# Token rows fetched by an indirect DMA and transposed, in place of products with the selection matrix

## The edit

The router part copies the token rows to SBUF unsplit (`rows_out`) and GpSimd writes them to DRAM (`toks`). For each item a small product with `sel` gives each slot its gate and its token number; VectorE turns the number into an integer offset, GpSimd starts an indirect DMA that fetches the 128 rows into `rows_in`, and TensorE transposes them in eight steps. An empty slot has token number 0. The product (`find`) and the DMA of the next item stand after block j = 4, the transposes ahead of block j = 10. `selt` is made by VectorE from the token numbers with a comparison, in place of two transposes of `sel` and a copy.

```diff
         @block.gpsimd
+            def fetch(i):
+                pool.wait_ge(next_done, i + 1)
+                pool.sem_inc(fetch_due, 1)
+                nc.gpsimd.indirect_dma_start(rows_in[:, :], None, toks[:, :],
+                                             bass.IndirectOffsetOnAxis(tokens_at[:, 0:1], 0)).then_inc(row_in, 16)
+
+            for b in range(4):
+                t, at = b % 2, slice((b // 2) * 512, (b // 2) * 512 + 512)
+                pool.wait_ge(row_done, b + 1)
+                nc.gpsimd.dma_start(toks[t * P:(t + 1) * P, at], rows_out[:, t, at]).then_inc(row_out, 16)
+            pool.wait_ge(row_out, 4 * 16)
+            fetch(0)
+            n = n_items(pool)
+            with pool.Fori(0, n, 1) as i:
+                fetch(i + 1)
         @block.scalar
-                    nc.scalar.copy(hth[:, b % 2, (b // 2) * 512:(b // 2) * 512 + 512], TOK[b][:, :]).then_inc(tokh_done, 1)
+                    nc.scalar.copy(rows_out[:, b % 2, (b // 2) * 512:(b // 2) * 512 + 512],
+                                   TOK[b][:, :]).then_inc(row_done, 1)
             def rows(i):
                 act.wait_ge(gath_done, i + 1)
-                nc.scalar.copy(slot_gate, pb[2][:, 0:1])
...
-                        if j == 10:
+                        if j == 9:
                             rows(i + 1)
-                        if j == 1:
-                            act.wait_ge(str_done, i + 1)
-                            nc.scalar.copy(selt[:, :], pb[3][:, 0:T]).then_inc(st_done, 1)
         @block.vector
-            def tokens():
-                for b in range(4):
-                    dve.wait_ge(tokh_done, b + 1)
-                    at = slice((b // 2) * 512, (b // 2) * 512 + 512)
-                    nc.vector.tensor_tensor(htl[:, b % 2, at], TOK[b][:, :], hth[:, b % 2, at].bitcast(F32),
-                                            ALU.subtract).then_inc(tokl_done, 1)
...
                 pick(0)
+                spots(0)
+                take_gates(0)
...
+            def spots(i):
+                dve.wait_ge(found, i + 1)
+                dve.wait_ge(st_done, i + 1)
+                nc.vector.tensor_copy(tokens_at[:, :], pb[2][:, 1:2])
+                nc.vector.tensor_copy(small[:, 177:179], pb[2][:, 0:2]).then_inc(next_done, 1)
+
+            def take_gates(i):
+                dve.wait_ge(next_done, i + 1)
+                dve.wait_ge(f32_done, i * 4 + FF)
+                nc.vector.tensor_copy(slot_gate, next_gate).then_inc(gate_done, 1)
+
+            def place(i):
+                dve.wait_ge(next_done, i + 1)
+                nc.vector.tensor_scalar(selt[:, :], token_no, next_token, None, ALU.is_equal).then_inc(st_done, 1)
...
+                        if j == 2:
+                            place(i)
+                            pick(i + 1)
...
-                        if j == 9:
-                            dve.wait_ge(str_done, i + 1)
-                            pick(i + 1)
-                        if j == 10:
-                            rows(i + 1)
...
+                        if j == 4:
+                            spots(i + 1)
+                        if j == 9:
+                            take_gates(i + 1)
+                            rows(i + 1)
         @block.tensor
+            def find(i):
+                pe.wait_ge(chosen, i * 2 + 2)
+                for t in range(TT):
...
+                    ins = mm(pb[2][:, 0:2], sel[:, t, :], pair, start=t == 0, stop=t == TT - 1)
+                ins.then_inc(found, 1)
+
             def gather(i):
+                pe.wait_ge(row_in, i * 16 + 16)
                 for c in range(KC):
-                    dst = pb[c // 4][:, (c % 4) * P:(c % 4 + 1) * P]
-                    for t in range(TT):
-                        mm(dst, hth[:, t, c * P:(c + 1) * P], sel[:, t, :], start=t == 0, stop=False)
-                        mm(dst, htl[:, t, c * P:(c + 1) * P], sel[:, t, :], start=False, stop=t == TT - 1)
-                for t in range(TT):
...
-                    ins = mm(pb[2][:, 0:1], sel[:, t, :].bitcast(F32), gate, start=t == 0, stop=t == TT - 1)
+                    ins = nc.tensor.transpose(pb[c // 4][:, (c % 4) * P:(c % 4 + 1) * P], rows_in[:, c * P:(c + 1) * P],
+                                              ident)
                 ins.then_inc(gath_done, 1)
             def moe():
                 route()
-                pe.wait_ge(tokl_done, 4)
-                pe.wait_ge(chosen, 2)
+                pe.wait_ge(row_done, 4)
+                find(0)
                 gather(0)
...
+                        if j == 10:
+                            gather(i + 1)
                         if j == 11:
                             turn(i, 3)
-                            pe.wait_ge(chosen, i * 2 + 4)
-                            pe.wait_ge(x_acc, i * 4 + 4)
-                            gather(i + 1)
...
                         if j == 1:
                             scatter(i)
-                            for t in range(TT):
-                                ins = nc.tensor.transpose(pb[3][:, t * P:(t + 1) * P], sel[:, t, :].bitcast(F32), ident)
-                            ins.then_inc(str_done, 1)
                         if j in TURN_AFTER[0:3]:
                             turn(i, TURN_AFTER.index(j))
+                        if j == 4:
+                            find(i + 1)
```

More of the change, by code:

```diff
@@ L107 @@
 C_IOTA = C_TRI + P
-C_COS = C_IOTA + P
+C_PAIR = C_IOTA + T
+C_COS = C_PAIR + 2 * TT * (ITEMS_MOST + 1)
 C_SIN = C_COS + 2 * T
@@ L194, in build @@
         braw = sb("braw", [P, BRAW, BIG], F32, over=across("q", 4 * BRAW * BIG))
-        hth = sb("hth", [P, TT, D], F32R, over="g")
-        htl = sb("htl", [P, TT, D], F32R, over="g", skip=4 * TT * D)
+        rows_out = sb("rows_out", [P, TT, D], F32, over="g")
+        rows_in = sb("rows_in", [P, D], F32, over="g", skip=4 * TT * D)
+        tokens_at = sb("tokens_at", [P, 1], mybir.dt.int32)
+        toks = nc.dram_tensor("toks", (T, D), F32, kind="Internal").ap()
         xgh = sb("xgh", [P, KC, P], F32R, over="mga")
@@ L202, in build @@
         inner = sb("inner", [P, 3 * P], F32, over="up", skip=12 * P)
-        sel = sb("sel", [P, TT, P], F32R, over="up", skip=24 * P)
+        sel = sb("sel", [P, TT, P], F32, over="up", skip=24 * P)
         selt = sb("selt", [P, T], F32R, over="up", skip=32 * P)
@@ L216, in build @@
         before = con[:, C_TRI:C_TRI + P]
-        slot_no = con[:, C_IOTA:C_IOTA + P]
+        slot_no, token_no = con[:, C_IOTA:C_IOTA + P], con[:, C_IOTA:C_PAIR]
         slot_of = small[:, 128:128 + 2 * 12].rearrange("p (i t) -> p i t", t=TT)
-        gate_of = small[:, 152:152 + 2 * 12].rearrange("p (i t) -> p i t", t=TT)
+        pair_of = con[:, C_PAIR:C_COS].rearrange("p (i t k) -> p i t k", t=TT, k=2)
+        gate_of = pair_of[:, :, :, 0]
         slot_gate = small[:, 176:177]
+        next_gate, next_token = small[:, 177:178], small[:, 178:179]
         plan = small[:, 180:184].bitcast(mybir.dt.int32)
@@ L272, in build @@
         logit_done, top, ex_done = sem("logit_done"), sem("top"), sem("ex_done")
-        tok_tr, tokh_done, tokl_done = sem("tok_tr"), sem("tokh_done"), sem("tokl_done")
+        tok_tr, row_done, row_out = sem("tok_tr"), sem("row_done"), sem("row_out")
         pos_done, plan_done = sem("pos_done"), sem("plan_done")
-        chosen, gath_done = sem("chosen"), sem("gath_done")
+        chosen, found, next_done, row_in, gath_done = (sem(n) for n in (
+            "chosen", "found", "next_done", "row_in", "gath_done"))
+        gate_done, fetch_due = sem("gate_done"), sem("fetch_due")
         xgh_done, xgl_done = sem("xgh_done"), sem("xgl_done")
-        str_done, st_done, trh_done = sem("str_done"), sem("st_done"), sem("trh_done")
+        st_done, trh_done = sem("st_done"), sem("trh_done")
         yh_done, yl_done, scat_done, x_acc = sem("yh_done"), sem("yl_done"), sem("scat_done"), sem("x_acc")
@@ L1011, in route @@
                 assert step[0] == CHOSE_AT
-                tokens()
                 dve.wait_ge(ex_done, 1)
@@ L1101, in moe @@
                             dve.wait_ge(fs_done, i * 4 + (FF + gr + 1))
+                            if gr == 0:
+                                dve.wait_ge(gate_done, i + 1)
                             nc.vector.scalar_tensor_tensor(out=inner[:, 0:w], in0=act3[:, 0:w], scalar=slot_gate,
@@ L1419, in route @@
                 keep_warm(WARM_SLOTS, pa[0])
+            def find(i):
+                pe.wait_ge(chosen, i * 2 + 2)
+                for t in range(TT):
+                    pair = pair_of[:, i, t, :] if isinstance(i, int) else \
+                        pair_of[:, bass.ds(i, 1), t, :].rearrange("p i k -> p (i k)")
+                    ins = mm(pb[2][:, 0:2], sel[:, t, :], pair, start=t == 0, stop=t == TT - 1)
+                ins.then_inc(found, 1)
             def gather(i):
+                pe.wait_ge(row_in, i * 16 + 16)
                 for c in range(KC):
```

(17 more changed lines are left out.)

## The program it belongs to

```python
def swiglu(h, w1, w3, w2):
    return (jax.nn.silu(h @ w1) * (h @ w3)) @ w2

def moe(h, router, w1, w3, w2):
    logits = (h @ router).astype(jnp.float32)
    top_val, top_idx = lax.top_k(logits, TOP_K)
    top_w = jax.nn.softmax(top_val, axis=-1)
    gate = jnp.sum(jax.nn.one_hot(top_idx, N_EXPERTS, dtype=jnp.float32) * top_w[..., None], axis=-2)
    out = jnp.zeros_like(h)
    for e in range(N_EXPERTS):
        out = out + gate[..., e:e + 1] * swiglu(h, w1[e], w3[e], w2[e])
    return out
```

## Where the time went without the edit

| | before |
|---|---|
| median of 3 runs | 1374.48 us (1374.37 to 1650.87) |
| the profiled execution's own time | 1373.67 us |
| its span in the profile | 1371.9 us |
| TensorE busy (products) | 1350.0 us, 98% |
| VectorE busy | 1126.8 us, 82% |
| ScalarE busy | 753.6 us, 55% |
| GpSimd busy | 3.4 us |
| mean granted TensorE clock | 0.991 |
| DMA | 295.67 MB, mean 216 GB/s |
| chain that ended last | TensorE 95%, VectorE 2%, ScalarE 1%, DMA 1% |

### One profiled run, no edit

One profiled execution on the slowest core, in us unless ns is written; L12 is line 12 of the kernel. 1 busy time (PEld: TensorE's weight loads), 2 busy tenths in 40 slices (PEclk: granted clock), 3 DMA queues, 4 the chain that ended last, 5 costly groups with the idle time before them and its releaser, 6 DMA issues.

```text
span 1371.9 us, 25302 instructions
## 1 busy us (share of the span) xinstructions
PE 1350.0 (98%) x9782; PEld 1306.3 (95%) x9782; DVE 1126.8 (82%) x1527; ACT 753.6 (55%) x837; POOL 3.4 (0%) x10
## 2 busy tenths in 40 slices
PE   8999999999999999999999999989999999999996
PEld 8998999999999999999899999989999999999996
DVE  5999998887676655699999798768888888889886
ACT  6534345565554444543443657446676766666664
POOL 0000000000000000000000000000000000000000
PEclk9999999999999999999999999989999999999998
DMA  7655544555465555455644455637988988888870
GB/s 259 202 193 187 162 144 141 171 169 183 154 207 183 181 184 183 149 192 196 192 138 150 147 177 181 218 140 267 354 312 316 344 305 325 346 316 315 337 271 31
DMA packets 57106, 295.67 MB, mean 216 GB/s; under 512 B 6336, under 2 KB 6464, under 8 KB 44608
## 3 DMA queue, kind: packets, MB, share of 16 engines
q1 hardware_dynamic: 57024, 294.51, 61.6%
HBM read 293.44 MB, written 1.05 MB: 215 GB/s over the span
## 4 chain that ended last, share of the span: by engine, by line
PE 95%; DVE 2%; ACT 1%; issue 1%; DMA 1%; SPq 0%; DVEq 0%; ACTq 0%
PE pa L1147 14%; PE pa L1151 14%; PE pa L1148 14%; PE pa L1472 9%; PE pa L1276 6%; PE pa L1451 6%; PE pa L1452 6%; PE pa L1455 6%; PE pb L1151 2%; PE pb L1148 2%; PE pb L1147 2%; PE pb L1427 1%; PE pb L1426 1%; PE pb L1299 1%; PE pb L1286 1%; PE pa L1192 1%
## 5 line engine op out<-in xcount | busy, mean ns | idle before, releaser
L389 ACT CAST whi<-raw 128x1024 fp32r<-128x1024 f32 x290 | 302.7, 1048 | 309.3 <-PE pa L1151 223.8
L665 DVE TENSOR_TENSOR wlo<-raw,whi 128x1024 fp32r<-128x1024 f32 x290 | 354.0, 1222 | 102.3 <-ACT whi L389 99.6
L969 DVE TENSOR_TENSOR blo<-braw,bhi 128x3072 fp32r<-128x3072 f32 (+1 forms) x98 | 302.5, 3094 | 44.1 <-ACT bhi L590 43.9
L590 ACT CAST bhi<-braw 128x3072 fp32r<-128x3072 f32 (+1 forms) x98 | 251.1, 2563 | 33.2 <-PE pa L1455 33.2
L677 DVE SCALAR_TENSOR_TENSOR cv<-up,con,cv 128x256 f32<-128x256 f32 x480 | 200.8, 479 | 0.0
L1147 PE MATMUL pa<-hnh,whi 128*128 128x256 f32 x768 | 189.9, 285 | 0.0
L1148 PE MATMUL pa<-hnl,whi 128*128 128x256 f32 x768 | 188.3, 283 | 0.0
L1451 PE MATMUL pa<-bhi,xgh 128*128 128x384 f32 (+1 forms) x512 | 163.6, 329 | 2.2 <-DVE xgl L1068 2.2
L1452 PE MATMUL pa<-bhi,xgl 128*128 128x384 f32 (+1 forms) x512 | 161.0, 324 | 0.0
L1148 PEld LDWEIGHTS pa<-hnl,whi 128*128 128x128 f32 x768 | 147.3, 192 | 0.0
L1147 PEld LDWEIGHTS pa<-hnh,whi 128*128 128x128 f32 x768 | 147.3, 192 | 0.0
(11 more groups left out here) (234 smaller groups left out, 2383.9 us busy)
## 6 DMA issues: line engine op xcount, KB each, us to landing
raw<-wts SPq DMA_DIRECT2D x290, 512.0 KB, 3.6
braw<-big SPq DMA_DIRECT2D x72, 1536.0 KB, 8.5
braw<-last_group SPq DMA_DIRECT2D x24, 1024.0 KB, 5.8
con<-consts SPq DMA_DIRECT2D x1, 1752.0 KB, 12.1
x<-xt SPq DMA_DIRECT2D x4, 256.0 KB, 5.7
out<-yout SPq DMA_DIRECT2D x4, 256.0 KB, 2.3
con<-consts SPq DMA_DIRECT2D x1, 137.5 KB, 2.2
```

What stands on the lines that cost most here:

```text
L389: nc.scalar.copy(whi[:, u % RING, :], raw[:, u % RING, :]).then_inc(hi_done, 1)
L590: nc.scalar.copy(bhi[:, j % BSPLIT, 0:w], braw[:, j % BRAW, 0:w]).then_inc(hi_done, 1)
L665: nc.vector.tensor_tensor(wlo[:, u % RING, :], raw[:, u % RING, :], whi[:, u % RING, :].bitcast(F32), ALU.subtract).then_inc(lo_done, 1)
L969: nc.vector.tensor_tensor(blo[:, j % BSPLIT, 0:w], braw[:, j % BRAW, 0:w], bhi[:, j % BSPLIT, 0:w].bitcast(F32), ALU.subtract).then_inc(lo ...
```

## Forecast, written ahead of the run

The prediction took TensorE to bound the expert loop and summed 1374.5 us, minus 21 for the loop, plus 5 for the first item, plus 2 for short waits, to 1360 us, 8 times in 10 within 1351 to 1371.

## Measured

Run time went up by 1.0%.

The changed kernel took 1388.86 us (median of 4 runs, 1386.71 to 1392.67) beside 1374.44 us for the kernel before on the same chip: a ratio of 1.0103 with a 95% interval of 1.0091 to 1.0115. The forecast was 1360 us, within 1351 to 1371. One execution of the kernel before took 1650.87 us, in a slow state, and the ratio leaves it out.

A forecast was written before the change was run, and what follows sets the result against it.

The forecast's parts named there:

- TensorE bounds the loop, so time taken from it comes off the end: Expert loop: TensorE busy all 53.0 us of an item, VectorE 45.52, so removed TensorE time shortens the kernel unless something fills in.
- The term of 21 us for eight items: Expert loop: 3.6 us of products and 0.3 of transposes removed, about 1.3 added; 2.6 us less per item, 21 over eight.
- The sizes of the work: TensorE per item: 32 selection products removed, 3.6 us; eight transposes added, about 1.3 us; two selection transposes removed, 0.3 us.
- short waits near the end of an item, 0.3 us: Near an item's end, TensorE may wait briefly for VectorE: some 0.3 us per item, 2 us together, added to the time.
- the sum for the loop: Loop terms of the forecast: 21 us saved on TensorE, against 2 us returning as short waits for VectorE.
- The fetch should be hidden: In the loop, the 0.5 MB fetch per item, issued five blocks or some 20 us ahead of use, should cost nothing.
- The start of the first item: Before the first expert product, nothing hides the fetch: 8 to 9 us where the gather took 3.6, about 5 us lost.
- The strongest way to a slower kernel: Indirect DMA over 25 us under the weight stream, TensorE waiting some 5 us per item, about 1400 us; slower by over 2%: 0.05.

## Looking back

### Why the prediction was wrong

**The main cause.** The removed products were TensorE's occupation while VectorE finished what the last block of an item needs. Ahead of that block VectorE has a queue without a gap, 10 us long before the change and 11 us after it: the low parts of three weight blocks, a product of activations, and last the low part of the transposed activations (`itl`). Before the change `itl` ended at 1082.20 and the gather kept TensorE busy until 1082.9, so only half a microsecond of the gather's 4 us could come off. Two measurements show it. With the gather's products simply left out of the loop of the old kernel, 3.6 us less for TensorE in each of eight items, it took 1380.05 us beside 1374.64, slower by a ratio of 1.0038 (1.0026 to 1.0050). And in a variant of the new kernel, whose rows are fetched 4 us earlier, 2.8 us less in that queue of VectorE per item, with TensorE's work unchanged, brought 1398.2 down to 1366.98 us. About half of these 31 us came from TensorE's clock, which stayed up behind the shorter wait. This is why nothing was gained. Three things made the kernel slower: the first item started 6.3 us later, an item at full clock took 0.65 us longer with VectorE's longer queue, and TensorE's clock fell after some of the waits, which cost about 3 us in the profiled execution (two items, 1.4 us each) and 6 us by the medians (what idle passes in the waits brought back). These sizes come from different executions and add up only roughly to the 14 us.

**"TensorE bounds the loop, so time taken from it comes off the end": the step that failed.** It rested on a mean over one item: TensorE busy for 53.0 of 53.0 us, VectorE for 45.5. Both are right, and neither says which engine is ahead at the last block. The term of 21 us for eight items came out as a loss of 7.6 us in the loop. That the time stayed within 2% of the old one, to which the prediction gave 0.90, doesn't bear its mechanism out.

**The sizes of the work were nearly right.** The gather was put at 3.6 us per item and the eight transposes at 1.3; they took 0.83 us at full clock. TensorE's busy time fell by 18.1 us over the whole kernel, with some products longer at a lower clock.

**VectorE's "short waits near the end of an item, 0.3 us" were the wrong size.** The wait for `itl` came to 16.2 us in seven items, 2.3 us on average, and to 3.3 us in the eighth. The change also lengthened VectorE's queue: the low parts of the fetched rows (1.28 us for `xgl`) now stand ahead of `itl`, and an item at full clock takes 53.9 us where it took 53.26. With the transposes and these casts back at their old place the kernel took 1383.81 us. Its shortest item took 53.2 us, 0.47 us of it from a low clock at its start, so about half a microsecond per item was gained there (an estimate) and lost again to the clock.

**TensorE's clock after the wait was not in the sum for the loop at all.** In the profiled execution after the change, the shortest of four, three of eight items show the first eight products of the last block at 2.9 to 3.1 us instead of 1.7, at a granted clock of 0.51 in the window from 1090.6 to 1094.0, which is the 1.2 GHz level. The Trainium skill ("TensorE: Matmul & The Clock Gate", Part 1: The HAM clock gate) has the same two levels and ties the lower one to idle stretches; the traces agree. Sixteen passes that compute nothing, put into the wait of each item, gave 1382.76 us instead of 1388.86. In the variant whose rows arrive earlier and whose wait is 3.3 us, the clock fell in all items, and 28 such passes brought 1398.2 down to 1382.02 us.

**"The fetch should be hidden": not quite, and it cost nothing by itself.** It was expected to be issued some 20 us ahead of its use. It was issued 12 us ahead, since VectorE reads the token numbers behind the low part of a block in its queue, 6 us after TensorE had them, and TensorE waited 5.2 us for the rows in seven items, 0.7 us each. With the clock held up, the kernel with late rows took 1382.76 us and that with rows in time 1382.02 us: TensorE waits for VectorE afterwards in either case. The Trainium skill ("DMA: Bandwidth & Descriptors", Anatomy of one DMA — SWDGE (gpsimd) path) fits a DMA of this kind with 2.0 us plus its bytes at 436 GB/s, an estimate of 3.2 us for 0.5 MB. The first fetch, with the weight stream idle, took 4.1 us, those in the loop 12.2 us, and the measurement decides.

**The start of the first item was nearly right.** It was put at 5 us lost, and the first expert product came 6.3 us later, 0.9 us of which was there before VectorE read the router's logits. The token numbers were there at 920.25, but the fetch went out at 922.33, when the write of the rows to DRAM had landed; that 2 us was not in the estimate. This part was read from the two traces and not tried by itself.

**The strongest way to a slower kernel** was put as a fetch of over 25 us that TensorE waits for. The kernel was slower, and by another way.

### What to carry to other kernels

Before work is taken from the engine that is busy all the time, look behind it: at the end of the removed stretch, find what the next instruction of that engine waits for and when that was ready. The gain is at most that slack (here 0.5 us of 4), however little the other engine is busy on average. Where an engine will wait, either shorten the other engine's queue ahead of that point, or leave something in the wait that keeps the clock.

### What the runs showed of the hardware

- Removing work can lengthen a kernel: with 3.6 us of products gone and idle time in their place, the last block ran at half clock in seven of eight items, and the time rose by 5 us.
- Products that compute nothing, put into a wait, more than paid for themselves: 16 passes (1.95 us) per item gained 6 us, 28 passes (3.29 us) gained 16 us in the variant with the longer wait.
- With eight transposes and a wait of 2.07 us behind the turn, the clock fell more often (in six of eight items, 1383.81 us) than with a wait of 2.3 us behind the two transposes of the turn alone (three of eight). With a wait of 1.1 us it fell in none. Each count is of one execution. The Trainium skill ("TensorE: Matmul & The Clock Gate", Part 4: PE-mode transpose) says that transposes don't count as busy for the clock in the way that products do; the comparison fits that, and no run took it apart.
- The same indirect DMA took 2.65 us to issue and 12.2 us to land at one place of VectorE's order, 0.94 and 7.0 us when it was issued 4 us earlier (medians). The issue has a pattern in the traces. In the changed kernel it began 0.4 to 0.5 us into a low part on VectorE (1070.86, with the low part from 1070.41 to 1072.70) and ended 0.8 us behind the end of that (1073.51), in all eight items. In the early one it began within 0.02 us of the low part that followed, and was through in 0.94 to 0.98 us. Once, in the early fetch with the 28 passes, it began 0.05 us behind such a low part of 3.36 us: it took 4.15 us and again ended 0.8 us behind it. Why the landing differs by more than the issue stays open.
- A releaser that the profile names can be a coincidence: `bhi` and `itl` ended within 0.01 us of each other, and the run that made one of them come earlier told which counted.
